# Two-layer mLSTM and gMLP trunk: the order of PSUM banks at each head, and the place and store time of four normed units

### What is the reference?

```python
def mlstm_layer(xn, w_in, conv_w, conv_b, gate_b, head_g, w_out):
    p = xn @ w_in                                   # [q | k | v | o | z | i | f]
    qk = jax.nn.silu(causal_depthwise_conv(p[..., :o1], conv_w, conv_b))
    ...
    hc = mlstm_cell(q * (MLSTM_QKD ** -0.5), k, v, ig, lf)
    hc = hc * jax.nn.sigmoid(o)
    hc = hc * lax.rsqrt(jnp.mean(hc * hc, axis=-1, keepdims=True) + EPS)
    y = hc.reshape(bsz, s, MLSTM_INNER) * head_g * jax.nn.silu(z)
    return y @ w_out

def reference(...):
    xn = rmsnorm(h, mlstm_norm_g[0]);  h = h + mlstm_layer(xn, ...)
    xn = rmsnorm(h, gmlp_norm_g[0]);   h = h + gmlp_layer(xn, ...)
    return rmsnorm(h, final_norm_g)
```

### What was edited?

`Banks.head(n)` is called at the start of each head but the first of a pass. It makes the ring `acc` begin with the PJ bank whose turn it is, then the other two, then PN, PK0, PK1, and sets the turn of `pj` to the bank that follows the last v projection. In the prefix stage the first four units (LATE = 4) are scaled into columns of `xe` where the units 10 to 13 of the order are written later; their stores are no longer issued right behind their scale but behind those of units 6 to 9, and what later writes these columns waits for them. The units from 4 on use the three buffers as before.

```diff
--- before.py
+++ after.py
@@ -118,6 +118,14 @@
         self.ring["tr"] = ["PT", "PS"] + (["PK0", "PK1"] if on else [])
         self.turn["tr"] = 0
 
+    def head(self, n):
+
+
+        a = self.turn["pj"] % 3
+        self.ring["acc"] = ["PJ%d" % ((a + k) % 3) for k in range(3)] + ["PN", "PK0", "PK1"]
+        self.turn["acc"] = 0
+        self.turn["pj"] = a + n % 6
+
     def next(self, ring):
         names = self.ring[ring]
         self.turn[ring] += 1
@@ -182,6 +190,15 @@
 
 
 EN_ROW = (0, 1, 0, 1, 0, 1, 0, 0)
+
+
+LATE = 4
+
+
+def xn_place(i):
+
+
+    return 3 + i if i < LATE else i % 3
 
 
 def pf_row(i):
@@ -335,7 +352,10 @@
 
         def n3(i):
             o.now("scale", "pf", i)
-            o.now("xnstore", i)
+            if i >= LATE:
+                o.now("xnstore", i)
+            if 6 <= i < 6 + LATE:
+                o.now("xnstore", i - 6)
             if i == 2:
                 o.now("hold")
                 for k in range(4, 8):
@@ -597,6 +617,8 @@
         ci = 0
         for h in range(H):
             o.now("hg", p, h)
+            if h:
+                banks.head(n)
             w = self.cur(("qk", h), 2)
             for pi, (u0, um) in enumerate(pieces_of(n)):
                 for b in range(4):
@@ -914,8 +936,25 @@
 class Norm:
 
 
-    def __init__(self, rows, xnb, gbc, junk, src):
-        self.rows, self.xnb, self.gbc, self.junk, self.src = rows, xnb, gbc, junk, src
+    def __init__(self, rows, xnb, gbc, junk, src, late=()):
+        self.rows, self.xnb, self.gbc, self.junk, self.src, self.late = rows, xnb, gbc, junk, src, late
+
+    def xn(self, i):
+
+        return self.late[i] if i < len(self.late) else self.xnb[i % len(self.xnb)]
+
+    def chunk(self, i, k):
+        x = self.xn(i)
+        return x[:, k // 4, k % 4 * 128:k % 4 * 128 + 128] if i < len(self.late) else x[:, k * 128:(k + 1) * 128]
+
+    def over(self, i, t):
+
+        return t.rearrange("p (a b) -> p a b", b=512) if i < len(self.late) else t
+
+    def old(self, i):
+
+        j = i - len(self.xnb)
+        return j if j >= len(self.late) else None
 
 
 class Dram:
@@ -951,7 +990,7 @@
         sem = lambda n: es.enter_context(nc.semaphore(n))
         self.engine = {n: sem(n) for n in ("mm_done", "act_done", "dve_done", "pool_done")}
         many = {"w_in": NW, "xr_in": 5, "xr_out": 5, "row_in": NM, "h_out": 4, "row_out": NM, "c_in": 2, "c_out": 2, "cst_out": 2,
-                "xn_out": 3, "xn_in": UNITS, "pf_in": 5, "fr_in": 4, "en_in": 2, "ne_in": 3, "gain_in": 1, "hg_in": 1,
+                "xn_out": 3 + LATE, "xn_in": UNITS, "pf_in": 5, "fr_in": 4, "en_in": 2, "ne_in": 3, "gain_in": 1, "hg_in": 1,
                 "ws_in": 1, "bs_in": 1, "consts_in": 1, "ident_in": 1, "wg_in": 1, "y_in": 3, "x_in": 4}
         self.dma = {n: [sem("%s%d" % (n, i)) for i in range(k)] for n, k in many.items()}
 
@@ -999,7 +1038,8 @@
         xnb, gbc = b.ring(3, [2048], BF16), b.get([2048], F32)
         rows = b.ring(2, [2048], F32) + q01 + [M.w[3][:, :, :].rearrange("p a b -> p (a b)").bitcast(F32)]
         norms["pf"] = Norm(rows, xnb, gbc, M.w[4][:, 0:4, :].rearrange("p a b -> p (a b)"),
-                           lambda i: Dm.xp[plan.pf_unit[i] * 128:(plan.pf_unit[i] + 1) * 128, :])
+                           lambda i: Dm.xp[plan.pf_unit[i] * 128:(plan.pf_unit[i] + 1) * 128, :],
+                           [xe[:, 4 * i:4 * i + 4, PAD:PAD + 512] for i in range(LATE)])
         xnl, xne = view(M.R1, 0, [nl, 2048], BF16), view(M.R4, 0, [ne, 2048], BF16)
         a = Lay(M.R4, ne * 4096)
         mt = a.get([KC, 512], BF16)
@@ -1127,14 +1167,13 @@
             if kind == "T":
                 _, c, i = ev
                 nrm = norms[c]
-                x = nrm.xnb[i % len(nrm.xnb)]
                 pe.wait_ge(dve_done, ("ident",))
                 pe.wait_ge(dve_done, ("scale", c, i))
                 for half in range(2):
                     pt = opened(("T", c, i, half))[:, :].bitcast(BF16).rearrange("p (j d) -> p j d", j=8)
                     for j in range(8):
                         k = half * 8 + j
-                        ins = te.transpose(out=pt[:, j, :], in_=x[:, k * 128:(k + 1) * 128], identity=M.ident[:])
+                        ins = te.transpose(out=pt[:, j, :], in_=nrm.chunk(i, k), identity=M.ident[:])
                     ins.then_inc(*mm_done.tells(("T", c, i, half)))
             elif kind == "gates":
                 c = ev[1]
@@ -1368,18 +1407,18 @@
             kind = ev[0]
             if kind == "sq":
                 _, c, i = ev
-                nrm, nx = norms[c], len(norms[c].xnb)
-                junk = nrm.xnb[i % nx] if nrm.junk is None or (c == "pf" and i >= 10) else nrm.junk
+                nrm, old = norms[c], norms[c].old(i)
+                junk = nrm.xn(i) if nrm.junk is None or (c == "pf" and i >= 10) else nrm.junk
                 act.wait_ge(landed(c, i), ("row", c, i))
                 if junk is nrm.junk:
                     after_square(("sq", c, i))
-                elif i >= nx:
-                    if plan.by_dma(c, i - nx):
-                        act.wait_ge(turned(c, i - nx), ("turn", c, i - nx))
+                elif old is not None:
+                    if plan.by_dma(c, old):
+                        act.wait_ge(turned(c, old), ("turn", c, old))
                     else:
-                        act.wait_ge(mm_done, ("T", c, i - nx, 1))
+                        act.wait_ge(mm_done, ("T", c, old, 1))
                     if c == "pf":
-                        act.wait_ge(xn_out[i % 3], ("xn", i - 3))
+                        act.wait_ge(xn_out[xn_place(old)], ("xn", old))
                 ta.activation(out=junk, in_=nrm.rows[plan.slot_of[c, i]], func=AF.Square, scale=D ** -0.5,
                               accum_out=smn(c, i, 0)).then_inc(*act_done.tells(("sq", c, i)))
             elif kind == "T":
@@ -1387,6 +1426,9 @@
                 use = uses["T", c, i, 0]
                 pt = M.bank[use.bank][:, :].bitcast(BF16).rearrange("p (j d) -> p j d", j=8)
                 act.wait_ge(mm_done, use.filled)
+                if c == "pf" and plan.pf_unit[i] < LATE:
+                    for k in (0, 1):
+                        act.wait_ge(xn_out[xn_place(k)], ("xn", k))
                 ta.activation(out=xdst(c, i, 0), in_=pt, func=AF.Copy).then_inc(
                     *empties(use, act_done, ("T", c, i, 0)))
             elif kind == "xlhalo":
@@ -1640,24 +1682,27 @@
             elif kind == "scale":
                 _, c, i = ev
                 nrm = norms[c]
-                nx = len(nrm.xnb)
+                old = nrm.old(i)
                 dve.wait_ge(gain_in, ("gain", c))
-                if i >= nx:
-                    if plan.by_dma(c, i - nx):
-                        dve.wait_ge(turned(c, i - nx), ("turn", c, i - nx))
+                if old is not None:
+                    if plan.by_dma(c, old):
+                        dve.wait_ge(turned(c, old), ("turn", c, old))
                     else:
-                        dve.wait_ge(mm_done, ("T", c, i - nx, 1))
+                        dve.wait_ge(mm_done, ("T", c, old, 1))
                     if c == "pf":
-                        dve.wait_ge(xn_out[i % 3], ("xn", i - 3))
+                        dve.wait_ge(xn_out[xn_place(old)], ("xn", old))
                 dve.wait_ge(pool_done, ("rs", c, i))
                 row = nrm.rows[i % 4 if c[0] == "nb" else plan.slot_of[c, i]]
-                tv.scalar_tensor_tensor(out=nrm.xnb[i % nx], in0=row, scalar=smn(c, i, 2), in1=nrm.gbc, op0=ALU.mult,
-                                        op1=ALU.mult).then_inc(*dve_done.tells(("scale", c, i)))
+                tv.scalar_tensor_tensor(out=nrm.xn(i), in0=nrm.over(i, row), scalar=smn(c, i, 2),
+                                        in1=nrm.over(i, nrm.gbc), op0=ALU.mult, op1=ALU.mult).then_inc(*dve_done.tells(("scale", c, i)))
             elif kind == "T":
                 _, c, i = ev
                 use = uses["T", c, i, 1]
                 pt = M.bank[use.bank][:, :].bitcast(BF16).rearrange("p (j d) -> p j d", j=8)
                 dve.wait_ge(mm_done, use.filled)
+                if c == "pf" and plan.pf_unit[i] < LATE:
+                    for k in (2, 3):
+                        dve.wait_ge(xn_out[xn_place(k)], ("xn", k))
                 tv.tensor_copy(out=xdst(c, i, 1), in_=pt).then_inc(*empties(use, dve_done, ("T", c, i, 1)))
             elif kind == "gates":
                 c = ev[1]
@@ -2007,7 +2052,7 @@
                     sp.wait_ge(mm_done, ("nk", 3))
                 sp.wait_ge(dve_done, ("scale", c, i))
                 dst = tmp[i] if c == "en" and i in plan.in_tmp else S[0 if c == "en" else c[1]].xunit(i)
-                ts.dma_start_transpose(out=dst, in_=norms[c].xnb[i % len(norms[c].xnb)]).then_inc(
+                ts.dma_start_transpose(out=dst, in_=norms[c].xn(i)).then_inc(
                     *x_in[k % 4].tells(ev))
             elif kind == "yturn":
```

(6 more changed lines are left out.)

### What did one profiled run look like?

One profiled execution on the slowest core, in us unless ns is written; L12 is line 12 of the kernel. 1 busy time (PEld: TensorE's weight loads), 2 busy tenths in 40 slices (PEclk: granted clock), 3 DMA queues, 4 the chain that ended last, 5 costly groups with the idle time before them and its releaser, 6 DMA issues.

```text
span 4678.1 us, 67985 instructions; the slowest of 8 cores (4605.8 to 4678.1 us)
## 1 busy us (share of the span) xinstructions
PE 4567.2 (98%) x25460; PEld 2322.3 (50%) x25460; DVE 1628.0 (35%) x2967; ACT 1465.6 (31%) x3285; POOL 634.4 (14%) x843
## 2 busy tenths in 40 slices
PE   5899999999999999999999999999999999999998
PEld 3564445555555544444444445555555444455543
DVE  4771033334434421103444224444334211044322
ACT  4651033333333321442222113444333214322211
POOL 1000012211111111100000022112121111000001
PEclk8999999999999999999999999999999999999999
DMA  8665375566667568654555997776676786564688
GB/s 211 130 113 100 70 159 74 83 90 91 91 86 93 77 139 180 124 82 74 73 73 72 221 251 126 97 105 95 97 88 88 136 184 119 90 91 75 88 146 219
DMA packets 502413, 537.88 MB, mean 115 GB/s; under 512 B 86464, under 2 KB 447296, under 8 KB 495296
## 3 DMA queue, kind: packets, MB, share of 16 engines
q0 software_dynamic: 368144, 335.63, 51.2%
q1 hardware_dynamic: 116512, 166.09, 13.1%
q10 hardware_dynamic: 17424, 31.73, 2.0%
HBM read 791.01 MB, written 60.56 MB: 182 GB/s over the span
## 4 chain that ended last, share of the span: by engine, by line
PE 92%; DMA 4%; DVE 1%; issue 1%; ACT 1%; SPq 0%; POOL 0%; DVEq 0%; ACTq 0%; POOLq 0%
PE ps_PJ L1242 22%; PE ps_PJ L1340 18%; PE ps_PJ L1316 8%; PE ps_PK L1316 5%; PE ps_PJ L1325 4%; PE ps_PJ L1232 4%; PE ps_PJ L1177 3%; PE ps_PK L1232 3%; PE ps_PK L1325 3%; PE ps_PK L1242 3%; PE ps_PJ L1199 2%; PE ps_PN L1316 2%; PE ps_PN L1232 2%; PE ps_PN L1242 2%; PE ps_PN L1325 2%; PE ps_PK L1199 1%
## 5 line engine op out<-in xcount | busy, mean ns | idle before, releaser
L1242 PE MATMUL ps_PJ<-sb_w,sb_xnT 128*128 128x512 bf16 x4784 | 1074.4, 379 | 1.1 <-ACT sb_scr L1505 1.1
L1340 PE MATMUL ps_PJ<-sb_xnT,sb_w 128*128 128x512 bf16 (+1 forms) x4096 | 850.3, 366 | 0.0
L1242 PEld LDWEIGHTS ps_PJ<-sb_w,sb_xnT 128*128 128x128 bf16 x4784 | 462.5, 98 | 534.9 <-issue 1.5
L1340 PEld LDWEIGHTS ps_PJ<-sb_xnT,sb_w 128*128 128x128 bf16 x4096 | 395.5, 98 | 402.4
L1942 POOL DMA_DIRECT2D sb_w<-w_in x288 | 256.7, 897 | 2327.4 <-PE ps_PJ L1340 332.8
L1316 PE MATMUL ps_PJ<-sb_w,sb_YT 128*128 128x512 bf16 x1984 | 447.0, 379 | 2.3 <-DMA sb_w<-w_out 1.6
L1717 DVE SCALAR_TENSOR_TENSOR sb_scr<-ps_PJ,sb_convw,sb_scr 128x384 f32<-128x384 f32 (+1 forms) x504 | 283.3, 566 | 112.2 <-ACT sb_scr L1450 73.4
L1316 PEld LDWEIGHTS ps_PJ<-sb_w,sb_YT 128*128 128x128 bf16 x1984 | 193.5, 98 | 234.2 <-issue 3.2
L1316 PE MATMUL ps_PK<-sb_w,sb_YT 128*128 128x512 bf16 x1280 | 291.3, 379 | 0.7 <-DMA sb_w<-w_out 0.7
L1232 PE MATMUL ps_PJ<-sb_xnT,sb_w 128*128 128x256 bf16 (+2 forms) x1536 | 216.3, 301 | 12.0 <-DMA sb_w<-w_in 11.5
L1325 PE MATMUL ps_PJ<-sb_w,sb_xnT 128*128 128x512 bf16 x944 | 207.3, 379 | 0.0
(11 more groups left out here) (253 smaller groups left out, 5525.8 us busy)
## 6 DMA issues: line engine op xcount, KB each, us to landing
sb_w<-w_in POOLq DMA_DIRECT2D x224, 1024.0 KB, 13.8
sb_w<-w_out POOLq DMA_DIRECT2D x64, 1024.0 KB, 15.7
sb_w<-w_in POOLq DMA_DIRECT2D x64, 512.0 KB, 12.0
h_scr<-sb_scr ACTq DMA_DIRECT2D x105, 256.0 KB, 6.3
sb_scr<-h_scr SPq DMA_DIRECT2D x28, 768.0 KB, 11.6
sb_YT<-xp SPq DMA_DIRECT2D x16, 1024.0 KB, 11.3
sb_scr<-xm SPq DMA_DIRECT2D x60, 256.0 KB, 6.4
sb_scr<-h_scr SPq DMA_DIRECT2D x58, 256.0 KB, 8.3
```

The source lines that it names most:

```text
L1242: ins = te.matmul(P[:, :], lhsT=S[p].x(kc, s), rhs=ws[kc // 8][:, kc % 8, :], start=(kc == 0), stop=(kc == KC - 1))
L1340: ins = te.matmul(P[:, 0:m * 128], lhsT=ws[kc // 8][:, kc % 8, dc * 128:(dc + 1) * 128], rhs=S[p].x(kc, u0, m), start=(kc == 0), stop=(kc ...
```

### What were the times without the change?

| | |
|---|---|
| time, median of 3 | 4684.48 us (4676.89 to 4689.02) |
| the profiled execution: time, span | 4682.23 us, 4678.1 us (core 1) |
| spans of the odd cores, of the even cores | 4669.9 to 4678.1, 4605.8 to 4618.5 us |
| TensorE busy | 4567.2 us, 98% |
| VectorE, ScalarE, GpSimd busy | 1628.0, 1465.6, 634.4 us |
| granted TensorE clock, mean of core 1 | 0.992 |
| DMA in the first slice of 117 us | 8 tenths busy, 211 GB/s |

### What was predicted before the run?

TensorE, busy 98% of the slowest core's span, was taken as the bound, so only idle stretches could give time. 11 - 2 + 5 = 14 us, from 4684.5 to about 4671 us, range 4661 to 4681.

### What happened to the run time?

About level: a run takes 0.19% less time than it did.

The kernel after the change takes 4673.24 us (median of 19 runs) against 4681.52 us (19 runs of the kernel before beside them). The ratio is 0.9981 with a 95% interval of 0.9973 to 0.9988: 8.9 us less, 5.6 to 12.6 by the interval. 4671 us with a range of 4661 to 4681 us had been forecast, a ratio of 0.9971; the sum had 14 us.

What follows compares the result with a forecast made beforehand.

Steps and rivals of the forecast that it cites:

- the bank order: At the heads' first projections: three PJ banks coming first remove TensorE's waits for PN, PK and a PJ bank; 11 us off.
- new waits: First output projection of an eight-unit pass meets the bank of the last z, then PN: about 2 us back.
- the opening: At the kernel's start: moving 1.5 MB of stores (about 7 us) away brings first weights and row loads earlier; 5 us kept.
- the opening's waits: TensorE's waits of 26.1 and 17.0 us for transposes needing scaled rows, taken as gating the opening.
- The other side: At 60 to 100 us the four stores delay rows 10, 11 and weights, projections meet PN: 4700 us; slower: 0.06.
- The wait of 14.7 us: Longest wait of transposes, placed at 60 to 100 us, where returning stores might delay rows 10 and 11 and weights.

### Why was the prediction nearly right, and which step missed?

The forecast was a gain of 14 us to 4671 us, 11 us from the bank order less 2 us of new waits, and 5 us from the opening; 8.9 us (5.6 to 12.6) and 4673.2 us were measured. The direction and the range held, and both mechanisms were at work. The sum was too high because it had no term for what follows once a stage is shorter. In the profile after, the heads gave 15.5 us and the first head began 5.7 us earlier, and two places gave 11.7 us back. That the total stayed in the range owes something to luck, since the heads gave 4.5 us more than had been put down for them.

**The main cause of the gain is the order of the banks.** It was forecast that three PJ banks at the head's start give the evictions of PN and PK time to end, and that 11 us of waits go. With the bank order alone the odd cores, which set the time, took 4664.7 instead of 4672.7 us, 8.0 +- 1.1 us less (means of many spans with their standard errors); with the opening's part (the place and the late stores of the four units) alone 3.2 +- 1.3 us less. In every kernel with the new order in the odd cores' program the heads behind each pass's first q and k projections became 5.2 us and 10.3 to 11.1 us shorter, 15.5 to 16.3 us in all, and in the others they did not. That is more than forecast. The waits of one core come to 12.4 us (mean of four odd cores), where the forecast took 11. And a long wait can also cost clock. TensorE of core 5 around the start of head 8 in pass 1, in windows of 6 us (busy time of PE, PEld, DVE, ACT, POOL, granted clock, DMA), in the kernel before:

```profile
3550.00:3556.00 6.00, 5.27 (x29) 2.45 (x27) 2.62 (x6) 2.84 (x6) 2.51 (x4) 1.00 0.21 44
3556.00:3562.00 6.00, 3.37 (x11) 1.60 (x12) 2.42 (x5) 0.00 (x0) 2.46 (x3) 0.72 0.63 79
3562.00:3568.00 6.00, 6.00 (x38) 3.62 (x37) 3.48 (x6) 2.84 (x9) 0.74 (x2) 1.00 1.25 135
```

and in the kernel after:

```profile
3546.00:3552.00 6.00, 6.00 (x31) 2.76 (x29) 2.74 (x7) 2.57 (x6) 2.03 (x3) 1.00 0.21 44
3552.00:3558.00 6.00, 6.00 (x41) 3.66 (x40) 4.68 (x9) 2.16 (x9) 3.69 (x5) 1.00 0.50 59
3558.00:3564.00 6.00, 6.00 (x43) 4.05 (x42) 5.10 (x10) 3.45 (x10) 0.00 (x0) 1.00 1.24 141
```

Before, a wait of 3.4 us for PN leaves TensorE busy for 5.27 and 3.37 of 6 us, and the granted clock of the second window is 0.72, a mean of the levels 2.4 and 1.2 GHz: the q and k projections of that head took 25.9 us, of the heads without such a wait 24.4 us. After, there is neither the wait nor the fall. On all four odd cores this wait had its fall. The other long wait of that pass, for PN at the start of head 2, had it on one core of four only. Core 5 with a wait of 3.5 us and core 7 with one of 3.2 us, kernel before:

```profile
2911.00:2917.00 6.00, 2.47 (x18) 1.45 (x17) 3.68 (x7) 0.60 (x1) 2.94 (x3) 1.00 0.71 82
2911.00:2917.00 6.00, 2.84 (x13) 1.39 (x12) 2.93 (x6) 0.53 (x1) 2.97 (x4) 0.74 0.35 41
```

So the clock explains some 1.5 us of the 3 to 4 us by which the heads gained more than their waits; the rest is not split. The Trainium skill, TensorE: Matmul & The Clock Gate, section "HAM oscillation — how this bites in real kernels", tells of kernels whose waits put the engine back to the lower clock again and again; the rows with 0.72 and 0.74 agree, and the row with 1.00 beside a wait of 3.5 us shows that not every such wait did so here.

**The new waits were sized well.** 2 us had been put down for the output projection that now meets PN; it waits 0.9 us, and 1.3 us more came in the gMLP, where no wait had been forecast; that the PJ banks' turns stand otherwise there is the likely reason, not a tested one.

**The opening: right in kind, its size not settled.** It was said that moving 1.5 MB of stores away brings the first weights and rows 5 us earlier. In the key projections at the start, counting the wait right ahead of the first one, TensorE idled 29.1 instead of 34.3 us; 4.1 of these 5.2 us are that one wait, for the first weights (6.1 us before, 2.0 us after, means of four cores). With the four stores issued at once, and nothing else changed, it idled 34.0 us again, so this idle time hangs on the late stores. The start of the first projection (36.4 instead of 40.4 us) was still 37.9 us with the stores at once, so the moved traffic is less than half of that part. What arrives at the end of the kernel is less certain. The late stores and the new place alone shortened the odd cores' span by 3.2 +- 1.3 us; added to the bank order on all cores they gave about 1 +- 2 us (8.9 less 8.0). The first head began 5.7 us earlier, at 662.5 instead of 668.2 us, but with the bank order alone, where the opening is untouched, it began at 662.4 us, and with the opening's part alone at 666.0 us: one execution of each kernel cannot give the size of this term.

**The step that missed: gains were added up as if each came through to the end.** 5.2 us were lost again in the first head of pass 0, where TensorE waits for the last normed row. Its 1 MB load took 7.4 to 7.8 us before and 10.7 to 13.5 us after. The even cores are earlier up to there by 12.4 us (a head that began its v projections at 674.0 us now does so at 661.6 us, means of four cores). Most of that is the new bank order, since a wait of 3.2 us fell away in every second head and the lower clock with it; 2.9 us of it were there at the v projections of their first head, where the new order does not act yet. So two weight loads of the even core beside, which had been issued behind this load, now go out 2.7 to 6.0 us ahead of it. The evidence is the pair of kernels in which the odd cores' program is the same (the opening's part alone) and only the even cores' bank order differs, each measured against the kernel before run beside it: with the old order on the even cores the load took 7.3 and 8.8 us and the odd cores' span was 3.2 us below before; with the new one 10.6 and 12.2 us, and the span was 2.8 us above. The difference is 6.0 +- 1.8 us, of which the first head's q and k projections have 4.0 us in the traces. Conversely, with both parts of the change but the old order on the even cores, the first head idled 7.1 instead of 11.6 us and the odd cores were 14.7 +- 2.5 us below before. That is the size of the forecast, but not its sum: the heads were 16.3 us shorter in that kernel, the first head began 3.1 us earlier, and the stretch behind the heads of pass 1 was 5.0 us longer.

The Trainium skill, HBM Reference, section "Specifications (TRN2)", says that the two cores of a domain share its bandwidth, and recommends measuring a DMA-bound change with both cores of the pair at work. The load times above agree in direction; which shared part it is, the runs do not show.

Both places were places of waits before the change. On core 1 of the kernel before the transposes of the first head (between 640 and 720 us) and the first q and k projections of pass 1 (between 2780 and 2850 us) waited

```profile
PE ps_PT L1137 <- DVE sb_YT L1654: 5.8, 2, 4.1
PE ps_PJ L1232 <- DMA sb_w<-w_in: 9.6, 1, 9.6
```

The prediction counted the 5.8 us among the opening's waits (26.1 us in all, of which 20.3 us lie in the first 260 us) and did not use the 9.6 us. A transfer that already ends late at a seam is where an earlier arrival is lost.

**What stays open.** The first head of pass 1 gave 6.5 us back together with the projection ahead of it. There TensorE waits for its own weights (8.1 us in one wait on core 7), and that stretch was 0.1 to 8.9 us longer than before in the experiments, without an order that one cause explains: 8.9 us with the opening's part alone, 0.6 us with the even cores' new order as well. One profile of each kernel does not settle it. Nor is it known why the stretch behind the heads of pass 1 grew by 5.0 and 6.3 us in the two kernels with the new order on the odd cores alone.

**The other side.** The danger named was that the stores, coming back in 1 KB pieces at 60 to 100 us, hold up rows 10 and 11 and give 29 us back. The first head began 5.7 us earlier, so that did not happen. The wait of 14.7 us that was named for this stretch is not in it: it is the wait of the very first transpose, which starts 14.69 us into the span.

### What carries over to other kernels?

At a seam between two stages that use the same PSUM banks, begin with those that were emptied longest ago; a wait of 3 us there cost about half as much again in clock where the clock fell. A core that is not the slowest is still not free: making it faster moves its loads, and here that cost the slowest cores 6.0 +- 1.8 us with the opening's part alone (with the bank order alone the 2.2 +- 1.7 us do not show a cost), so try the change on the cores that set the time first and read the others' issue times beside the loads that gate them. Sum gains only up to the next wait for a transfer. And where stages differ by a few us from one execution to the next, take the worth of a part from many spans and not from one trace.

### What was not expected of the hardware?

The time of a 1 MB load of one core hangs on what the core beside it does: 7.3 to 8.2 us when two weight loads of the neighbour (1 MB each as written) went out behind it, 10.1 to 13.5 us when the first had gone out 2.7 us or more ahead. It seems to go the other way too: with the late stores of the odd cores the even cores' first v projections began at 108.0 us instead of 110.9 us (means of four), though nothing in the even cores' program differs up to there. The even cores lost more by their 3.2 us waits than the waits: a head's q and k projections there took 33.1 us with one and 31.4 us without. And two cores of one execution with nearly the same wait in the same place, 3.5 and 3.2 us, had granted clocks of 1.00 and 0.74 in the same 6 us.
